# Encoder step with routed experts: signed ranks, lists made ahead, half a weight part behind the gather, ten identity matmuls

**Profile.** How to read it: one execution, slowest core, us unless ns; L and a number is a source line. 1 busy time by engine, 2 the same in 40 slices (tenths; PEclk the granted TensorE clock), 3 DMA queues, 4 the chain that set the end, 5 groups by cost and what they waited for, 6 DMA issues and landing times.

```text
span 1163.6 us, 11497 instructions
## 1 busy us (share of the span) xinstructions
PE 1032.4 (89%) x4528; PEld 540.7 (46%) x4528; DVE 458.5 (39%) x770; ACT 186.1 (16%) x486; POOL 113.1 (10%) x167
## 2 busy tenths in 40 slices
PE   6999999999999999999998699987876889887880
PEld 3577744555445446777656343333332233333320
DVE  4169645563664024013227743322222233322224
ACT  0156233433113101012101000000000000000001
POOL 1200001132016000000000010010000000100002
PEclk9999999999999999999998699999989899989995
DMA  8221130312233433212085599999999999999977
GB/s 254 73 73 54 45 123 1 134 52 82 74 108 103 177 145 145 73 57 89 1 355 200 220 397 427 427 427 426 428 427 426 422 427 427 426 427 427 413 297 251
DMA packets 56548, 277.50 MB, mean 238 GB/s; under 512 B 13360, under 2 KB 15280, under 8 KB 44336
## 3 DMA queue, kind: packets, MB, share of 16 engines
q1 hardware_dynamic: 43648, 256.01, 54.7%
q10 hardware_dynamic: 7808, 11.32, 2.7%
q0 software_dynamic: 5040, 9.45, 2.2%
HBM read 273.34 MB, written 18.61 MB: 251 GB/s over the span
## 4 chain that ended last, share of the span: by engine, by line
PE 69%; DMA 18%; DVE 6%; SPq 4%; issue 2%; ACT 0%; POOL 0%; ACTq 0%; DVEq 0%; POOLq 0%
PE bank L497 23%; DMA arena<-in_exp_w_down_dram 15%; PE bank L485 13%; PE bank L882 12%; PE bank L872 6%; SPq L1089 4%; PE bank L501 2%; PE bank L747 2%; PE score_pair L721 2%; PE bank L635 1%; DVE arena L1675 1%; DMA arena<-expert_rows 1%; PE score_pair L551 1%; PE bank L585 1%; DMA arena<-in_w_in_dram 1%
## 5 line engine op out<-in xcount | busy, mean ns | idle before, releaser
L497 PE MATMUL bank<-arena 128*128 128x512 f32 x640 | 285.0, 599 | 2.6 <-DMA arena<-in_w_in_dram 1.9
L882 PE MATMUL bank<-arena 128*64 128x512 f32 x1024 | 238.3, 622 | 38.5 <-issue 35.2
L497 PEld LDWEIGHTS bank<-arena 128*128 128x128 f32 x640 | 119.7, 191 | 147.0 <-issue 145.5
L882 PEld LDWEIGHTS bank<-arena 128*64 128x64 f32 x1024 | 83.4, 143 | 190.6 <-issue 189.4
L485 PE MATMUL bank<-arena 128*128 128x288 f32 x640 | 156.1, 406 | 0.0
L872 PE MATMUL bank<-arena 128*64 128x512 f32 x512 | 119.5, 621 | 26.6 <-DMA arena<-in_exp_w_down_dram 19.5
L485 PEld LDWEIGHTS bank<-arena 128*128 128x128 f32 x640 | 121.4, 190 | 33.8 <-issue 0.4
L1298 ACT ACTIVATE arena<-bank 128x512 f32<-128x512 f32 (+6 forms) x135 | 61.7, 493 | 378.3 <-PE bank L497 112.5
L872 PEld LDWEIGHTS bank<-arena 128*64 128x64 f32 x512 | 39.9, 142 | 95.1 <-issue 83.5
L1521 ACT ACTIVATE arena<-bank,arena 128x512 f32<-128x512 f32 x17 | 11.7, 687 | 428.3 <-PE bank L882 404.4
L2045 DVE SCALAR_TENSOR_TENSOR arena<-bank,arena 128x512 f32<-128x512 f32 x34 | 25.5, 751 | 109.8 <-PE bank L872 102.8
(11 more groups left out here) (295 smaller groups left out, 928.1 us busy)
## 6 DMA issues: line engine op xcount, KB each, us to landing
arena<-in_exp_w_gate_dram SPq DMA_DIRECT2D x30, 2048.0 KB, 33.0
arena<-in_exp_w_up_dram SPq DMA_DIRECT2D x30, 2048.0 KB, 37.7
arena<-in_exp_w_down_dram SPq DMA_DIRECT2D x28, 2048.0 KB, 34.7
arena<-in_w_in_dram SPq DMA_DIRECT2D x7, 2048.0 KB, 8.5
out_dram<-arena SPq DMA_DIRECT2D x4, 1024.0 KB, 10.5
arena<-in_w_mem_k_dram SPq DMA_DIRECT2D x2, 2048.0 KB, 10.3
arena<-in_w_mem_v_dram SPq DMA_DIRECT2D x2, 2048.0 KB, 8.6
arena<-in_w_out_dram SPq DMA_DIRECT2D x2, 2048.0 KB, 12.7
```

The lines of the kernel that those rows point to most:

```text
L497: ins = mm(b[:, :], x, w[:, k, :], start=k == 0, stop=k == KC - 1)
L882: ins = mm(bank[own, :], xgT[:, k, own], w[j][:, k, :], start=k == 0, stop=k == KC - 1)
```

**Starting point.**

- time, median of 3: 1164.29 us (1164.19 to 1165.81)
- the profiled execution: 1165.38 us, its span 1163.6 us
- TensorE busy: 1032.4 us (89%)
- VectorE busy: 458.5 us (39%)
- DMA read: 273.34 MB, at 427 GB/s in most slices from 660 us on

**Reference program.**

```python
def hier_moe(h, wg_r, bg_r, we_r, be_r, w_gate, w_up, w_down):
    xf = h.reshape(B * T, D)
    glog = xf @ wg_r + bg_r
    g_idx = argmax(glog)                      # one of 4 groups
    g_w = softmax(glog)[g_idx]
    elog_g = (xf @ we_r + be_r) of group g_idx   # 8 experts
    top_v, top_i = lax.top_k(elog_g, 2)
    gate = softmax(top_v) * g_w
    e_idx = g_idx * 8 + top_i                 # 2 of 32 experts
    return grouped_experts(xf, e_idx, gate, w_gate, w_up, w_down)

# each expert, over the rows that chose it:
hb = jax.nn.silu(xb @ w_gate[e]) * (xb @ w_up[e])
y = (hb @ w_down[e]) * gate
```

**Change tried.**

- The matrix `upper` gets -1024 on its diagonal, so a picked expert's rank comes out of TensorE less 1024, below zero, and the rank of one that wasn't picked stays at zero or more. One compare of the four near columns with `near_iota` (0 to 63, less 1024) then gives the one-hot matrices of all four experts (`near_hots`), without the products and sums with `oh`. The stored rank adds 1024 again.
- The list values (`near_vals`: token and standard deviation) are written ahead of it. `near_tokens` does two products for a tile, each for a pair of experts, with two columns instead of four.
- Tile 2 gets its ranks on its own (`ranks(2, 3)`), so that the last call has two tiles instead of three.
- `keep_running` multiplies the identity by itself into an unused bank: four times after the lists of the first three tiles, once after the last ranks, five times after the last lists.
- The second half of the part (1, 3), an up-matrix of the second pair, is issued when the first gather has landed. It stood before the last part with its first half.
- VectorE copies the first pair's rows ahead of the last seven steps of the ordering.

```diff
+PICKED = 1024.0
...
-        half4 = fixed(4)
+        near_iota = fixed(CAP)
+        near_vals = fixed(NT, 2)
...
-                for k in range(2):
-                    for t in range(a, b):
-                        rows = TILES[t][1]
-                        ins = mm(near_list, hot_s[0:rows, k, t, :], list4[0:rows, k, t].rearrange("p v i -> p (v i)"), start=k == 0 and t == 0,
-                                 stop=k == 1 and t == SAMPLE, skip_group_check=True)
+                for t in range(a, b):
+                    rows = TILES[t][1]
+                    for i in range(2):
+                        ins = mm(near_list[:, 2 * i:2 * i + 2], near_hots[0:rows, t, i, :], near_vals[0:rows, t, :], start=t == 0 and i == 0,
+                                 stop=t == SAMPLE, skip_group_check=True)
                 return ins
...
             router(3, HIGH)
+            pe.wait_ge(sel_ready, 2)
+            ranks(2, 3)
             turn_x(4, 1)
             router(4, HIGH)
-            pe.wait_ge(near_hot, 1)
+            pe.wait_ge(near_hot, 2)
             near_list = A.open(pe)[:, 0:4]
             mark["near"] = A.filled % 3
-            near_tokens(0, 2)
-            pe.wait_ge(sel_ready, 2)
-            ranks(2, NT)
-            pe.wait_ge(near_hot, 2)
-            near_tokens(2, NT).then_inc(near_full, 1)
+            idle_bank = A.banks[(A.filled + 1) % 3]
+
+            def keep_running(n):
+
+                for _ in range(n):
+                    mm(idle_bank[:, :], ident, ident.unsqueeze(1).broadcast_to([P, 4, P]), start=True, stop=True)
+
+            near_tokens(0, 3)
+            pe.wait_ge(a_free, A.filled)
+            keep_running(4)
+            pe.wait_ge(sel_ready, 3)
+            ranks(3, NT)
+            keep_running(1)
+            pe.wait_ge(near_hot, 3)
+            near_tokens(3, NT).then_inc(near_full, 1)
+            keep_running(5)
...
                     q = part_place(i, m)
-                    in_halves = 16 if q >= NPART and q % NPART < 2 else 0
+                    in_halves = 16 if q >= NPART and q % NPART < 2 or q % NPART == NPART - 1 else 0
                     pe.wait_ge(w_ld[q % NPART], 16 * (q // NPART + 1) + in_halves)
...
             sp.wait_ge(x_st0, 16)
-            load_part(1, 3, 3)
+            late_part = NPART - 1
+            assert part_place(1, 3) == late_part
+            sp.dma_start(part_in[late_part][:, 0:4, :], weights_of(1, 3)[:, 0:4, :]).then_inc(w_ld[late_part], 16)
             sp.wait_ge(lg_full, NT)
             load_part(1, 2, 2)
+            sp.wait_ge(xg_ld[0], 16)
+            sp.dma_start(part_in[late_part][:, 4:8, :], weights_of(1, 3)[:, 4:8, :]).then_inc(w_ld[late_part], 16)
...
             n.settle()
-            n.step(g.affine_select(out=upper, in_=upper, pattern=[[1, P]], compare_op=ALU.is_gt, fill=0.0, base=0, channel_multiplier=-1))
+            n.link(g.affine_select(out=upper, in_=upper, pattern=[[1, P]], compare_op=ALU.is_gt, fill=0.0, base=0, channel_multiplier=-1))
+            n.step(g.affine_select(out=upper, in_=upper, pattern=[[1, P]], compare_op=ALU.not_equal, fill=-PICKED, base=0,
+                                   channel_multiplier=-1))
             n.step(g.affine_select(out=bdmask, in_=bdmask, pattern=[[1, P]], compare_op=ALU.is_ge, fill=0, base=0, channel_multiplier=-1))
...
             n.step(v.memset(ones32, 1.0))
-            n.step(v.memset(half4[:, 0:4:2], 0.0))
-            n.step(v.memset(half4[:, 1:4:2], float(CAP)))
             n.step(v.memset(moves[:, 0:4], 0.0))
...
             n.step(v.tensor_copy(iota32, iota_s[:, 0:NE]))
+            n.step(ts(near_iota, iota_s[:, 0:CAP], -PICKED, None, ALU.add))
+            n.step(v.tensor_copy(near_vals[:, :, 0], tokv))
...
-            def near_slots(a, b):
+            def near_rows(a, b):
...
                 got = bank[:, 0:nt * NE].rearrange("p (t e) -> p t e", e=NE)
-                n.step(ts(own4[:, c], got[:, :, 0:4], float(CAP), None, ALU.is_lt))
-                n.step(tt(rank4[:, c], got[:, :, 0:4], per_tile(half4, nt), ALU.add))
-                if b < NT:
-                    V.done(v.tensor_copy(rank[:, c], got))
-                n.settle()
-                n.link(tt(valid4[:, :, c], oh[:, :, c, 0:4], twice(rank4[:, c]), ALU.mult))
-                n.link(red(lo_f[:, :, c], valid4[:, :, c], AX_X, ALU.add))
-                n.step(tt(hot_s[:, :, c], iota_s.unsqueeze(1).unsqueeze(1).broadcast_to([P, 2, nt, P]), wide(lo_f[:, :, c], P), ALU.is_equal))
-                return bank
-
-            def near_values(a, b):
-
-                c = slice(a, b)
-                n.link(tt(valid4[:, :, c], oh[:, :, c, 0:4], twice(own4[:, c]), ALU.mult))
-                n.link(red(pair4[:, :, c], valid4[:, :, c].rearrange("p k t (i j) -> p k t i j", j=2), AX_X, ALU.add))
-                n.step(tt(list4[:, :, c, 0], pair4[:, :, c], twice(wide(tokv[:, c], 2)), ALU.mult))
-                tt(list4[:, :, c, 1], pair4[:, :, c], twice(wide(rstd[:, 12 + a:12 + b], 2)), ALU.mult).then_inc(near_hot, 1)
+                n.step(v.tensor_copy(near_vals[:, c, 1], rstd[:, 12 + a:12 + b]))
+                tt(near_hots4[:, c], wide(got[:, :, 0:4], CAP), near_iota.unsqueeze(1).unsqueeze(1).broadcast_to([P, nt, 4, CAP]),
+                   ALU.is_equal).then_inc(near_hot, 1)
+                ins = ts(rank[:, c], got, PICKED, None, ALU.add)
+                if b == NT:
+                    n.step(ins)
+                    ins = v.tensor_copy(cnt, bank[:, nt * NE:(nt + 1) * NE])
+                V.done(ins)
...
             router_logits(2)
-            n.link(choose(2, 3))
-            near_slots(0, 2)
+            near_rows(0, 2)
+            choose(2, 3).then_inc(sel_ready, 1)
             add_stats(4)
-            near_values(0, 2)
+            near_rows(2, 3)
             router_logits(3)
...
             choose(3, NT).then_inc(sel_ready, 1)
-            bank = near_slots(2, NT)
-            near_values(2, NT)
-            n.step(v.tensor_copy(rank[:, 2:NT], bank[:, 0:(NT - 2) * NE].rearrange("p (t e) -> p t e", e=NE)))
-            V.done(v.tensor_copy(cnt, bank[:, (NT - 2) * NE:(NT - 1) * NE]))
+            near_rows(3, NT)
             ve.wait_ge(near_full, 1)
-            listed = A.banks[mark["near"]][:, 0:4].rearrange("p (v i) -> p v i", v=2)
+            listed = A.banks[mark["near"]][:, 0:4].rearrange("p (i v) -> p v i", v=2)
             ts(near_row, listed[:, 0], float(NOROW), None, ALU.add).then_inc(near_ready, 1)
...
                 n.link(tt(rk32, rk32, tmp32, ALU.add))
+
+            def copy_rows(S, n):
+
+                for half in range(2):
+                    k = slice(4 * half, 4 * half + 4)
+                    ve.wait_ge(S.tx_full, 2 * n + half + 1)
+                    tt(xgT[:, k, :], pair[:, half, :].rearrange("p (k t) -> p k t", k=4),
+                       gain_rows[:, k].unsqueeze(2).broadcast_to([P, 4, P]), ALU.mult).then_inc(S.xT_cp, 1)
+
+            copy_rows(SP_, 0)
             n.link(tt(pos, others, rk32, ALU.mult))
...
-            copy_rows(SP_, 0)
```

More of the change, by code:

```diff
@@ L293, in encoder @@
         r_d = early(NT)
[L294 to L298, removed]
         slotf = early(2, NT)
@@ L304, in encoder @@
         hot_s = kept(2, NT, P)
+        near_hots = area(OZ + 2048 + 2 * NT * NE, NT, 2, P)
+        near_hots4 = area(OZ + 2048 + 2 * NT * NE, NT, 4, CAP)
         order_cmp = area(OZ + 2048 + 2 * NT * NE, NE, NE)
@@ L1990, in _ @@
             v.tensor_copy(order_i, tmp32).then_inc(order_ready, 1)
-            def copy_rows(S, n):
-                for half in range(2):
-                    k = slice(4 * half, 4 * half + 4)
-                    ve.wait_ge(S.tx_full, 2 * n + half + 1)
-                    tt(xgT[:, k, :], pair[:, half, :].rearrange("p (k t) -> p k t", k=4),
-                       gain_rows[:, k].unsqueeze(2).broadcast_to([P, 4, P]), ALU.mult).then_inc(S.xT_cp, 1)
-            copy_rows(SP_, 0)
             n.link(ts(pos, pos, float(CAP), None, ALU.mult))
```

**Predicted.** DMA was taken to bound the kernel from the weight-load restart to about 1100 us. First matmuls 4.4 to 6.3 us earlier plus 2.9 from the clock, less some loss, gave 5.5 to 8.4, likeliest 7: 1157.3 us, range 1154.0 to 1161.0.

**After the run.** New time over old: 0.9979, so close to no change.

| | before | after |
|---|---|---|
| time, median | 1164.29 us (1163.44 to 1165.81) | 1162.26 us (1158.40 to 1163.87) |
| ratio, with its 95% interval | | 0.9979 (0.9971 to 0.9986) |
| the profiled execution, its span | 1165.38, 1163.6 | 1163.18, 1161.2 |

The change took 2.0 us off, or 0.2%, where 7 were forecast. The times after also lie further apart: 5.5 us against 2.4.

The account below looks back on a forecast made before the run.

Parts of the forecast that it names:

- The way to the gather: Router, lists and gather before the first products: rows ready 2.5 to 3.7 us earlier, first weight matmuls 4.4 to 6.3.
- The clock in the first products: First pair's two products, 16.84 us at half clock: held at full clock by ten identity matmuls, they gain 2.9 us.
- that the end moves nearly as far as the DMA restart: From the restart (661.72 us) to about 1100 us, DMA share 0.96 or more: the kernel's end follows the restart.
- VectorE's list work: Ended at 663.7 us behind the slow products; moves only about 3.6 us, so first hidden-row transposes may wait.
- The ways to a smaller gain and to a slower kernel: Clock falling near 633.8: ranks some 2 us later, gain nearer 5. Identity matmuls at half clock: 1166 us; slower 0.02.

**Why the prediction was wrong.**

The forecast was a gain of 7 us, 1157.3 with a range of 1154.0 to 1161.0; the kernel took 1162.26, a gain of 2.0. The direction was right, the size outside the range.

The main cause: the weight loads restarted 7.8 us earlier, but the way from there to the end of the first pair's down product, for which these loads wait next, became 3.3 us longer (26.0 us instead of 22.7). So the weights behind it came only 4.3 us earlier, and in the profiled execution 1.8 us of that went at the end of the kernel.

- **The way to the gather, right.** The forecast had the rows of the first pair ready 2.5 to 3.7 us earlier and the first weight matmuls 4.4 to 6.3 (its own terms add up to 4.3 to 5.5). Measured: 3.0 (642.50 against 645.50) and 4.9 (650.27 against 655.14). That the second fits is in part luck: the gather took 0.4 us longer (4.95 instead of 4.57), and the copies put ahead of the ordering saved 1.4 us of waiting (0.50 instead of 1.92) where 1 was forecast.
- **The clock in the first products, right.** It was to save another 2.9 us; the products took 13.95 us instead of 16.84. The restart of the weight loads came 7.8 us earlier.
- **The step that failed: that the end moves nearly as far as the DMA restart.** The forecast took this from the DMA engines being 0.96 busy or more from the restart on. Weights stream through ten places; after the restart four come free, about 20 us of transfer (8.4 MB at 427 GB/s), and the stream then needs the two that the end of the first down product frees. In the kernel before, that end came just as the loads ran out (the DMA share was 0.77 from 684 to 685 us, the next loads started at 684.38). In the kernel after it came only 4.4 us earlier, and the DMA engines stood nearly idle from 677 to 680 us. With the ten identity matmuls taken out the restart came 3.3 us later, yet the loads behind the down product started at 679.90 instead of 679.98, and the weights of the 13th of the 16 pairs of experts landed at 1012.57 instead of 1012.75.
- **A term that was seen and sized too small: VectorE's list work.** The forecast let its end move by about 3.6 us. It moved by 0.3: the lists ended at 663.37 instead of 663.71, because VectorE, with the copies put ahead of the ordering, stood 2.71 us waiting for the gathered rows. The first activation waits for these lists, so TensorE lost 1.60 us before it could transpose the first pair's hidden rows. With the lists made behind the hidden rows the loads behind the down product started 2.6 us earlier, the weights of the 13th pair landed 1.1 us earlier, and the kernel took 1159.93 us.
- **A term that was missing: the clock after that wait.** The forecast thought of a fall of the clock ahead of the ranks, not behind the first products. The granted clock was 0.50 at 673 us (1.2 of 2.4 GHz), and the first down product took 8.78 us instead of 7.09. The 7.8 us at the restart, less 1.60 and 1.69, leave 4.5; 4.4 were measured. With two identity matmuls in the wait the product took 7.09 us and the kernel 1160.16.
- **A second missing term: the end.** Of the 4.3 us by which the weights of the 13th pair landed earlier, the time kept 2.0. In the profile of the kernel after, the last hidden transposes still came 4.3 us earlier (1120.40 against 1124.68). Then the last down product ran partly at half clock, 8.78 us without waiting for weights; in the kernel before it had run at full clock and waited for its last weights. That cost 1.2 us, and the last fetch of the experts' rows another 0.6 (13.82 us instead of 13.20), for a reason that stays open. With the waits of the last two pairs filled as well as the one in the first pair, the lead was 6.1 us at the first down product, 6.0 at the landing and 5.8 in the time (1158.58 us). The six matmuls at the end alone gave 1161.70, an interval that overlaps that of the change, so by time the size of this term by itself stays open.
- **The ways to a smaller gain and to a slower kernel** (the clock falling near 633.8 us; identity matmuls at half clock pushing back the ranks and overrunning the gather) came about in part. The clock was at 0.50 from 635 to 637 us, the four identity matmuls ahead of the ranks took 5.17 us instead of an estimated 3.4 at full clock, and the ranks began at 639.92, 1.0 us behind the 638.95 of before instead of 2 to 3. The five fitted into the wait, with 1.65 us to spare.

**What to carry to other kernels.**

Where a stream of loads waits for buffers to come free, follow not only the release that starts it again but the next ones: an earlier start is worth no more than the release at which the stream next runs dry. A step put ahead of others on an in-order engine can fill it with waiting; compare the end of that engine's chain, not its start. In this kernel filling TensorE's waits ahead of the first products moved the fall of its clock to the next wait, so each wait on the path up to the limiting release, and at the end of the kernel, has to be looked at. And a slow product costs nothing where the next one would have waited for its weights anyway.

**What the runs showed of the hardware.**

- The four identity matmuls ahead of the ranks took 5.17 us in the profile after, 5.15, 5.33, 6.05, 6.62 and 6.72 us in the others; 3.4 would be full clock, an estimate from their eight records at 0.43 us each. The code up to there is the same in all of them; when the clock came back was not. The Trainium skill, page "TensorE: Matmul & The Clock Gate", section "Part 1: The HAM clock gate", says that the number of cold matmuls (those at half clock) varies from run to run of one kernel; the traces agree.
- In the kernel after, the granted clock fell to 0.50 some 0.9 us into the first down product, behind a wait of only 1.60 us, 0.74 us of transposes and another wait of 0.79 us. In the kernel before, with no wait ahead of the transposes and 0.78 us behind them, the down product ran its 7.09 us.
- With the waits of the first and the last pairs filled, the five times lay within 0.24 us of each other (1158.48 to 1158.72); the twelve of the change spread over 5.5 us, and the fastest of them, 1158.40, lies next to these five.
- The gather, from its issue to the first transpose, took 4.57 us before (646.68 to 651.25) and 4.95 after (643.66 to 648.61). Half a part, 1 MB, was put behind it, but it was issued 3.0 us earlier and ran beside the other weight loads for longer: the DMA engines moved 393 GB/s or more up to 647 us before and up to 645 after, 0.3 us and 1.3 us past the issue. It did not become faster.
